# Nine in place of five of ten up-projection blocks by seven half products, with two sets of memory for their sums

### Which function is being tuned?

```python
def swiglu(h, w1, w3, w2):                       # first layer: "a0f"
    return (jax.nn.silu(h @ w1) * (h @ w3)) @ w2

def channel_mixer(h, w_up, ffn_dw_w, ffn_dw_b, w_down):   # third and fourth layer: "b0f", "b1f"
    u = causal_depthwise_conv(h @ w_up, ffn_dw_w, ffn_dw_b)   # 3 taps
    a, b = jnp.split(u, 2, axis=-1)
    return (jax.nn.silu(a) * b) @ w_down
```

### What does the change do?

In each dense feed-forward the blocks 2 to 10 are done by seven products, where before it were 2, 4, 6, 8 and 10. The three sums in memory of their own get two places, used in turn (`room`), and the sums of a block wait for the block two before it in place of the one before. The down projection keeps its two units by seven products.

```diff
-UP_MIXED = (2, 4, 6, 8, 10)
-DOWN_MIXED = (1, 2)
+UP_MIXED = {"a0f": tuple(range(2, 11)), "b0f": tuple(range(2, 11)), "b1f": tuple(range(2, 11))}
+DOWN_MIXED = {"a0f": (1, 2), "b0f": (1, 2), "b1f": (1, 2)}
...
+        readers = []
         for i in range(1, nu):
...
-            if i in UP_MIXED:
+            if i in UP_MIXED[S]:
                 pair = [s_unit(S, parts[0], "h", ea, [c], [])]
                 pair.append(s_unit(S, parts[1], "h", eb, [], [c], pair=1))
-                if i == UP_MIXED[0]:
+                n = UP_MIXED[S].index(i)
+                for u in pair:
+                    u.update(room=n % 2)
+                if n >= 2:
+                    pair[0]["read"] = readers[n - 2]
+                readers.append(pair[1]["g"])
+                if n == 0:
                     out.insert(-1, ph("t_mix", S=S, rhs="h"))
                 out.insert(-1, ph("w_mix", unit=pair[0]))
                 out += pair
...
                 out.append(s_unit(S, parts, rhs, evacs(i), cs, cs))
+                if i > DOWN_MIXED[S][0]:
+                    out[-1]["read"] = out[-2]["g"]
...
-        it["read"] = mixed[n - 1]["g"] if n else None
...
-        PAIRS_AT = {"a": hb + 2560 + 2048, "b": temp2 + 2560}
+        PAIRS_AT = {"a": (hb + 2560 + 2048, hb + 2560 + 2048 + 3072), "b": (temp2 + 2560, 28 * T)}
...
-            own = [work[:, PAIRS_AT[at] + 1024 * i:PAIRS_AT[at] + 1024 * (i + 1)].rearrange(
+            base = PAIRS_AT[at][it["room"]]
+            own = [work[:, base + 1024 * i:base + 1024 * (i + 1)].rearrange(
```

More of the change, by code:

```diff
@@ L270, in s_unit @@
         u = unit(parts, rhs, evac, load, free, mode="S")
-        u.update(bank=(ff_bank(), ff_bank()), S=S, mix=state["mixed"], pair=pair, sums=u["g"] - pair)
+        u.update(bank=(ff_bank(), ff_bank()), S=S, mix=state["mixed"], pair=pair, sums=u["g"] - pair, room=0, read=None)
         state["mixed"] += 1
@@ L307, in down_units @@
             parts = [(cs[0], half, 256, 0, 0), (cs[1], half, 256, 0, half)]
-            if i in DOWN_MIXED:
+            if i in DOWN_MIXED[S]:
                 out.append(s_unit(S, parts, rhs, evacs(i), cs, cs))
+                if i > DOWN_MIXED[S][0]:
+                    out[-1]["read"] = out[-2]["g"]
             elif i < 3 or not split:
@@ L321, in mixes @@
     def mixes(S, downs, slots):
-        for n, i in enumerate(DOWN_MIXED):
+        for n, i in enumerate(DOWN_MIXED[S]):
             at = slots.setdefault(i - 1 if n else -1, [])
@@ L859, in build @@
         assert hb + 2560 + 5 * KD * P <= WN - D and temp2 + 2560 + 3072 <= WN and 28 * T + 4 * KD * P <= 52 * T
-        assert 28 * T + 2 * KD * P <= hb
+        assert 28 * T + 2 * KD * P <= hb and hb + 2560 + 2048 + 2 * 3072 <= WN - D and 28 * T + 3072 <= 44 * T
         def four(rhs):
```

### What did one profiled run look like?

The page is one execution under the profiler, slowest core; times in us unless marked ns, Lnnn a source line. Parts: engine busy times, 40 slices in busy tenths (PEclk is TensorE's granted clock), DMA queues, the critical chain, the costliest instruction groups (busy, mean ns, idle before and its releaser), DMA issues. The chain is left out here.

```text
span 2703.8 us, 52312 instructions
## 1 busy us (share of the span) xinstructions
PE 2631.0 (97%) x22946; PEld 2072.8 (77%) x22946; DVE 1181.3 (44%) x2490; ACT 510.3 (19%) x996; POOL 94.2 (3%) x181
## 2 busy tenths in 40 slices
PE   7999999999979999999999899999999999999999
PEld 6688999978855545646646647788999997889998
DVE  2655666476521101101101104676577636765663
ACT  3322100323210000000000003243122023331220
POOL 0000110000100000000000000000000000000000
PEclk9999999999979999999999999999999999999999
DMA  9536675655469998999999995335665553354432
GB/s 379 194 140 243 231 286 221 241 196 178 172 282 405 412 398 362 425 426 408 425 426 407 426 425 214 131 137 187 230 210 187 219 215 124 134 200 178 164 121 102
DMA packets 70353, 707.07 MB, mean 262 GB/s; under 512 B 7792, under 2 KB 8048, under 8 KB 31600
## 3 DMA queue, kind: packets, MB, share of 16 engines
q1 hardware_dynamic: 44640, 610.92, 56.4%
q0 software_dynamic: 25488, 92.81, 9.8%
HBM read 702.65 MB, written 1.05 MB: 260 GB/s over the span
## 5 line engine op out<-in xcount | busy, mean ns | idle before, releaser
L1099 PE MATMUL psum<-hT,ring 128*128 128x256 f32 x3584 | 789.2, 380 | 0.0
L1099 PEld LDWEIGHTS psum<-hT,ring 128*128 128x128 f32 x3584 | 676.6, 190 | 96.1 <-ACT work L1718 2.0
L1380 PE MATMUL psum<-ring,work 128*32 128x256 f32 x6720 | 379.1, 388 | 28.0 <-DMA ring<-in_m 28.0
L1380 PEld LDWEIGHTS psum<-ring,work 128*32 128x32 f32 x6720 | 235.1, 112 | 169.6 <-issue 44.2
L2437 DVE TENSOR_TENSOR work<-work,psum 128x256 f32<-128x256 f32 (+1 forms) x84 | 32.6, 388 | 483.2 <-ACT work L1744 483.2
L1099 PE MATMUL psum<-work,ring 128*128 128x256 f32 x1096 | 239.5, 379 | 0.3 <-DVE hT L2041 0.3
L1099 PEld LDWEIGHTS psum<-work,ring 128*128 128x128 f32 x1096 | 207.5, 190 | 29.5 <-DVE hT L2041 0.7
L2480 DVE CUSTOM_DVE_ANT_0 mod_in<-mod_in,c_rows,cols 128x1024 f32<-128x1024 f32 x152 | 192.1, 1279 | 25.0 <-DMA mod_in<-in_mods 24.8
L2627 POOL DMA_DIRECT2D mod_in<-in_mods x176 | 93.5, 531 | 2339.1 <-DVE ada L2480 2293.7
L1114 PE MATMUL psum<-hT,ring 128*128 128x128 f32 x1408 | 163.8, 278 | 4.2 <-DMA ring<-in_w_in 2.3
L1114 PEld LDWEIGHTS psum<-hT,ring 128*128 128x128 f32 x1408 | 162.0, 194 | 4.9 <-DMA ring<-in_w_in 2.4
(11 more groups left out here) (282 smaller groups left out, 2562.6 us busy)
## 6 DMA issues: line engine op xcount, KB each, us to landing
ring<-in_m SPq DMA_DIRECT2D x112, 2048.0 KB, 16.0
work<-in_m SPq DMA_DIRECT2D x56, 2048.0 KB, 17.4
ring<-in_w_in SPq DMA_DIRECT2D x46, 2048.0 KB, 8.5
mod_in<-in_mods POOLq DMA_DIRECT2D x176, 512.0 KB, 5.3
ring<-in_up SPq DMA_DIRECT2D x22, 2048.0 KB, 8.0
ring<-in_f SPq DMA_DIRECT2D x11, 2048.0 KB, 8.9
ring<-in_down SPq DMA_DIRECT2D x16, 1408.0 KB, 6.3
ring<-in_w_o SPq DMA_DIRECT2D x8, 2048.0 KB, 8.4
```

The costliest lines, as they stand in the source:

```text
L1099: last = mm(gbank(it["bank"])[:, j, :], wt[:, k, col0 + j * P:col0 + (j + 1) * P], rhs[:, k0 + k, :], start=(n == 0), stop=(n == total - 1))
L1380: last = mm(o[32 * j:32 * j + 32, at * T:(at + 1) * T], picked[n][:, k, 32 * part:32 * part + 32], wts[j // 2][:, k, j % 2 * T:(j % 2 + 1) ...
```

### How fast was the old version?

| | |
|---|---|
| median of 3 runs | 2705.38 us (2704.81 to 2706.64) |
| the profiled execution's own time | 2705.95 us |
| its span in the profile | 2703.8 us |
| TensorE (PE) busy | 2631.0 us, 97% of the span |
| VectorE (DVE) busy | 1181.3 us, 44% |
| ScalarE (ACT) busy | 510.3 us, 19% |
| seven-product matmuls (L1139), from hT and ring, work and ring, work, hT and work | 480, 1008, 876, 240 |
| plain matmuls of L1099 from hT and ring | 3584, 789.2 us busy |
| mean granted TensorE clock | 0.99 |

### What was expected?

TensorE was taken to bound the feed-forwards, if VectorE delivers the sums in time. Gains of 5.2 + 5.2 + 0.7 = 11.1 us gave 2694.3 us, between 2689.3 and 2699.5.

### Did it help?

The kernel needs nearly the same time, 0.29% less.

The median fell from 2706.06 us (11 runs, 2702.58 to 2709.33) to 2697.68 us (11 runs, 2695.82 to 2700.47). The ratio is 0.9971, with a 95% interval of 0.9963 to 0.9978: faster by about 8 us.

A forecast was written before the change was run, and what follows sets the result against it.

The forecast's parts named there:

- TensorE's price: Dense feed-forwards' up projections: a seven-product block takes TensorE 12.51 us against 13.82 plain; twelve more are worth 15.7 us.
- VectorE below 12.51 us a block in the last feed-forward: Last dense feed-forward: a mixed block costs VectorE about 11.7 us, so the whole 5.2 us is gained.
- The first feed-forward gets its whole 5.2 us: First dense feed-forward: VectorE needs about 11.9 us a mixed block, under 12.5, so the whole 5.2 us is gained.
- TensorE waits 4 to 5 us in the middle feed-forward: Middle dense feed-forward: VectorE, at 13.3 to 13.8 us a block, lags about 1.1 us each; waits take nearly all the gain.
- The reserve: Middle feed-forward: 4.8 us of slack before the sums are wanted absorbs the first lag of 1 to 2 us.
- The lag is gone before the down projection: Middle feed-forward's end: the last block makes no next sums, so VectorE's lag is gone before the down projection.
- The second memory takes away the wait for the readers: Sums of weights in the up projections: a second memory removes the wait for readers; no separate size given.
- The feared case: All three feed-forwards: waits between engines stretch mixed blocks to about 14.5 us, some 2729 us; slower by over 0.2%: 0.04.

### Why the time came out as it did

**The main cause.** A block by seven products takes TensorE 12.51 us where a plain one takes 13.82, and twelve blocks more of that kind are worth 15.7 us. The kernel became only about 8 us faster (0.9971, 0.9963 to 0.9978) because every such block also costs VectorE four sums of weights (about 4.7 us) and a costlier evacuation, 7.2 us in all (86 us for the twelve). In the middle dense feed-forward VectorE then needed 13.5 to 14.7 us a block and held TensorE for 7.25 us, more than the 5.2 us gained there; in the first it held TensorE for another 1.2 us. With VectorE's modulation columns inside the middle feed-forward cut from 1024 to 8 elements, which leaves out most of their sums and nothing else, TensorE's waits there were gone: the stretch from its block 2 to its down projection fell from 119.81 to 112.56 us and the kernel from 2697.68 to 2691.67 us.

**TensorE's price (12.51 us for a block by seven products, and nothing else bounding the blocks where VectorE keeps up): right.** The last feed-forward took 112.56 us for its nine blocks, 12.51 each, against 117.78 us before: 5.22 us, as forecast.

**VectorE below 12.51 us a block in the last feed-forward: right.** It was busy 11.6 us of each 12.51 (11.7 forecast), and TensorE never waited. A sum of 1024 elements took 1.22 us in the trace. The Trainium skill, page "VectorE: DVE Perf Modes", section on the TRN2 errata, gives (N + 151)/0.96 ns for an fp32 `tensor_tensor` add of N elements; an estimate by it for 1024 elements is 1.22 us. The trace agrees.

**The first feed-forward gets its whole 5.2 us: missed by a fifth.** It gained 4.1 us, and in a run with the same code in this stretch only 2.8 us. VectorE was busy 11.4 us a block in the mean and about 12.1 us in blocks full of columns; 11.9 were forecast, though the terms given for it (16.2 less 0.7 less three columns of 1.28) make 11.6. With the pauses between its instructions its work took 12.47 us a block, so it had no reserve, and transfers of columns that came late (4.4 us in the stretch, 5.6 us in the run that gained 2.8) put it behind until the last block waited 1.2 us. With the columns' work there cut short the stretch was 112.56 us in one execution, though VectorE still waited 5.0 us for transfers. The forecast took a work below 12.51 us as enough and put VectorE's own waits at nothing.

**TensorE waits 4 to 5 us in the middle feed-forward: the right mechanism, too small.** It waited 7.25 us, so that the stretch lost 2.0 us where 0.7 us of gain was forecast. The mis-sized term is the excess of VectorE's time over TensorE's 12.51 us: 1.1 us a block, 7.7 us over seven blocks, was used. Measured were 0.96 us in four blocks with one column and 2.17 us in three with two, 10.4 us over the seven. The reserve was right: 2.8 to 3.8 us forecast (4.8 us of slack less a first lag of 1 to 2), 3.1 us measured, as 10.4 less 7.25. The amount of work was not too low either (12.8 to 14.0 us busy, 13.3 in the mean, against 13.3 to 13.8 forecast). What was left out are about 0.7 us per block in which VectorE starts nothing, because an instruction waits for the one before it. The waits set in at block 6, once the reserve was used up, and came in every block from there.

**The lag is gone before the down projection: nearly.** The last block makes no next sums, but 0.26 us of wait were left in the first down unit.

**The second memory takes away the wait for the readers: right, and needed.** Alone, with five blocks, it did nothing (2705.84 us, 0.9996, 0.9987 to 1.0005). With nine blocks and only one memory the kernel took 2703.89 us (0.9990, 0.9981 to 0.9999), and the middle stretch 123.16 in place of 119.81 us, since VectorE waited 2.9 us for a reader at its start. So the reserve before TensorE needs the sums is real, but it delays the waits and does not cure a VectorE that has more work than TensorE. Where VectorE had less (last feed-forward) one memory was enough, 112.55 us.

**The feared case**, in which hand-overs stretch the blocks of all three feed-forwards to 14.5 us, did not come: in the first and the last, 17 of 18 blocks took 12.51 us.

The sum of the three stretches is 7.3 us against the 11.1 forecast. The medians differ by 8.4 us, of which the stretches and the 0.26 us behind the middle one place 7.0; the interval of the ratio reaches from about 6 to 10 us, so there is no contradiction. The range, 2689.3 to 2699.5 us, held the result because its 5 us to either side were more than the two misses, 2.7 us in the middle and 1.1 us in the first feed-forward. The forecast had built no part of it from late transfers or from pauses between instructions, so to that extent it was luck.

With five blocks in the middle feed-forward and nine in the others the stretch there was 117.79 us, two less than with nine; the whole time, 2696.33 us, cannot be told from the change's 2697.68. The change would better have left that feed-forward alone, or moved its 16 columns first. A version that moves them was not tried; with their work left out VectorE took 12.49 us a block there against TensorE's 12.51, so it would only just have kept up.

### What carries over to other kernels?

A trade of one engine's work for another's is decided per stage and per period: add what the helper engine does in one period, its dead time between dependent instructions included, and compare it with the bounding engine's new, shorter period. Where it is more, the helper sets the pace and extra buffers only postpone the first wait; where it is less by only a few per cent, late transfers on the helper can use up the rest, as in the first feed-forward here. The busy share of the whole kernel (VectorE 44% before, 47% after) says nothing of this.

### What did the hardware show beyond that?

- A VectorE instruction that needs the result of the one just ahead of it started 1.25 us after that one's start, an independent one 1.14 us after (both 128x1024 in fp32, 1.22 us long). Small in itself, it adds up with some ten such places in a block to the 0.7 us per block in which VectorE started nothing. That is read from the gaps of the timeline; no run took these pauses away.
- When TensorE waits for sums in the middle of a unit, the profile still counts most of the period as busy: 13.52 of 14.68 us, where the same matmuls take 12.51 us unhindered. In such a stretch the length against an undisturbed one is the measure, not the busy time.
